# The delta stage of a decoder layer on one Trainium2 core: the state times k inside the scan, k computed an item ahead, the triangle before the spread

**Trace summary.** The page is one execution under the profiler, slowest core; times in us unless marked ns, Lnnn a source line. Parts: engine busy times, 40 slices in busy tenths (PEclk is TensorE's granted clock), DMA queues, the critical chain, the costliest instruction groups (busy, mean ns, idle before and its releaser), DMA issues. The chain is left out here.

```text
span 2889.8 us, 43917 instructions
## 1 busy us (share of the span) xinstructions
PE 2430.8 (84%) x13430; PEld 2031.7 (70%) x13431; DVE 1781.7 (62%) x2899; ACT 1052.4 (36%) x1865; POOL 1268.6 (44%) x1785
## 2 busy tenths in 40 slices
PE   6567879999999999999996995299999999999800
PEld 3456767877888787888865885288888888888700
DVE  1456666666667666666665776564466856466357
ACT  3323232333233323332321111264466746465222
POOL 1365544443434344334423554252356644355166
PEclk9789999999999999999998997599999999999955
DMA  8533444433243323352345442494689977688575
GB/s 340 209 105 117 164 133 154 155 137 137 89 161 135 139 84 138 135 198 96 126 188 179 147 145 103 160 364 176 239 307 382 345 293 277 251 323 312 209 272 208
DMA packets 250820, 566.06 MB, mean 196 GB/s; under 512 B 54956, under 2 KB 105396, under 8 KB 241332
## 3 DMA queue, kind: packets, MB, share of 16 engines
q1 hardware_dynamic: 226900, 480.25, 45.6%
q0 software_dynamic: 11808, 43.00, 4.4%
q10 hardware_dynamic: 11968, 41.03, 3.5%
HBM read 446.32 MB, written 117.88 MB: 195 GB/s over the span
## 5 line engine op out<-in xcount | busy, mean ns | idle before, releaser
L1251 PE MATMUL handed_pa<-handed_hm,handed_w_hi 128*128 128x512 f32 x2016 | 661.8, 410 | 2.3 <-ACT delta_conv_in L893 2.3
L2107 POOL TENSOR_TENSOR expert_down_lo<-expert_raw,expert_down_hi 128x1024 fp32r<-128x1024 f32 x128 | 329.1, 2602 | 203.2 <-ACT expert_down_hi L2143 203.2
L1251 PE MATMUL handed_pa<-handed_hm,handed_w_lo 128*128 128x512 f32 x1008 | 417.6, 414 | 0.0
L1251 PEld LDWEIGHTS handed_pa<-handed_hm,handed_w_hi 128*128 128x128 f32 x2016 | 361.4, 192 | 56.0 <-ACT delta_conv_in L893 3.0
L2200 DVE TENSOR_TENSOR expert_up_lo<-expert_raw,expert_up_hi 128x1024 fp32r<-128x1024 f32 x256 | 328.6, 1353 | 13.9 <-ACT expert_up_hi L2143 13.1
L908 ACT ACTIVATE delta_tanh<-delta_conv_acc 128x512 f32<-128x512 f32 x96 | 60.6, 631 | 591.2 <-DVE delta_conv_acc L1018 591.2
L1018 DVE SCALAR_TENSOR_TENSOR delta_conv_acc<-delta_conv_in,handed_conv_all,delta_conv_acc 128x512 f32<-128x512 f32 x288 | 263.7, 916 | 4.6
L2143 ACT CAST expert_up_hi<-expert_raw 128x1024 fp32r<-128x1024 f32 x256 | 246.9, 1063 | 53.1 <-DMA expert_raw<-in_w_up 53.1
L1251 PEld LDWEIGHTS handed_pa<-handed_hm,handed_w_lo 128*128 128x128 f32 x1008 | 191.4, 190 | 34.3
L1279 PE MATMUL delta_b<-delta_inv,delta_lower 128*128 128x128 f32 x768 | 124.9, 287 | 59.5 <-ACT delta_k_end L921 54.8
L2295 PE MATMUL expert_p_gate<-expert_up_hi,expert_x_hi 128*128 128x512 f32 x384 | 155.6, 405 | 13.2 <-DVE expert_x_lo L2206 10.0
(11 more groups left out here) (346 smaller groups left out, 5567.4 us busy)
## 6 DMA issues: line engine op xcount, KB each, us to landing
expert_raw<-in_w_gate SPq DMA_DIRECT2D x128, 512.0 KB, 7.1
expert_raw<-in_w_up SPq DMA_DIRECT2D x128, 512.0 KB, 8.4
expert_raw<-in_w_down SPq DMA_DIRECT2D x64, 1024.0 KB, 9.0
handed_w_hi<-w_split SPq DMA_DIRECT2D x24, 2048.0 KB, 7.8
handed_w_lo<-w_split SPq DMA_DIRECT2D x24, 2048.0 KB, 12.6
y_rows<-expert_y_out ACTq DMA_DIRECT2D x50, 512.0 KB, 6.5
handed_w_raw<-in_w_in SPq DMA_DIRECT2D x128, 128.0 KB, 2.6
w_split<-handed_w_hi SPq DMA_DIRECT2D x8, 2048.0 KB, 6.5
```

Source lines behind the costliest of these rows:

```text
L1251: last = nc.tensor.matmul(bank_of(c, i)[:], w[i % 2][:, k, c, :], hm[:, (i // KT) % 2, (0, 1, 0)[part], k, :], start=(n == 0), stop=(n == ...
L2107: nc.gpsimd.tensor_tensor(lo, raw[i][:, j, :], hi.bitcast(F32), ALU.subtract).then_inc(lo_made[i], 1)
```

**Timings so far.**

| | us |
|---|---|
| median of 3 runs | 2894.07 (2893.83 to 2895.73) |
| the profiled execution | 2891.48 |
| its span | 2889.8 |

**Reference program.**

```python
qkv = jax.nn.silu(causal_dwconv(qkv, conv_w))      # 4 taps
q, k = l2_normalize(q), l2_normalize(k)
beta = jax.nn.sigmoid(b)
lmat = jnp.einsum('bhnid,bhnjd->bhnij', kb, k) * decay * strict     # kb = k * beta
u = triangular_solve(lmat + eye, vb)                                # vb = v * beta
w = triangular_solve(lmat + eye, kb * jnp.exp(gc)[..., None])
qk = jnp.einsum('bhnid,bhnjd->bhnij', q, k) * decay
def step(S, xs):
    v_new = un - jnp.einsum('bhck,bhkv->bhcv', wn, S)
    o = (qn * exp(gn)) @ S + qkn @ v_new
    S = S * exp(g_last) + (kn * exp(g_last - gn)).T @ v_new
```

**Patch.** The scan takes over what w did. Per tile, TensorE multiplies k with the state (into bank b5), VectorE forms exp(g) times that minus v (`carried_values`), TensorE multiplies with the inverse, VectorE negates (`new_values`), TensorE makes the state's increment. So `k_beta`, the w matmuls and `w_neg` go. k has two buffers, and its silu for item i + 2 is made at the end of item i; the first tap is a scaled copy on ScalarE inside `evacuate`; the convolution has three accumulators. `scale_keys` stands ahead of `normalise_output` and `spread_inverse`. Pieces 0 and 1 of the weights are split on VectorE, `roots` follows `invert_base`, and the triangle of item 0 goes out and back on ScalarE's DMA queue. The fillers are dealt out anew: 7 instead of 13 at the end of an item.

```diff
-FILL_Q, FILL_K, FILL_MID, FILL_NEXT, FILL_W, FILL_V, FILL_S = 6, 12, 5, 4, 6, 5, 4
+FILL_Q, FILL_K, FILL_MID, FILL_NEXT, FILL_V, FILL_O, FILL_CARRY, FILL_NEW, FILL_STATE = 6, 12, 5, 4, 3, 4, 3, 4, 3
...
-        conv_acc = sb("conv_acc", [P, 2, QW])
+        conv_acc = sb("conv_acc", [P, 3, QW])
...
+        act_q, act_v = (sb(f"act_{n}", [P, QW]) for n in "qv")
+        act_k = [sb(f"act_k{i}", [P, QW]) for i in range(2)]
...
-        w_neg, v_new, o_norm, q_grown = expo, sq_k, v_beta, act_q
+        v_new, prod, o_norm, q_grown = sq_k, sq_k, o_out, act_q
...
-        ACC = (0, 1, 0)
+        IN = (0, 1, 0)
+        ACC = (0, 1, 2)
...
-            fetch_base(0)
...
                 if i + 2 < H:
-                    split_low(i + 2, 0)
-                    split_low(i + 2, 1)
-                roots(i)
-                if i + 2 < H:
                     split_low(i + 2, 2)
                     split_low(i + 2, 3)
                 if i + 1 < ITEMS:
                     invert_base(i + 1)
+                roots(i)
...
+                after(silu_done[c], i)
+                nc.scalar.activation(conv_acc[:, ACC[c], :], conv_in[:, a, 0:QW], ACT.Copy, scale=conv_all[:, i % H, c, 0:1]).then_inc(tap[0][c], 1)
...
+            def store_lower(i):
+                act.wait_ge(lower_done, i + 1)
+                act.dma_start(low_rows[0:P * QW].rearrange("(p w) -> p w", p=P), lower[i % 2][:]).then_inc(low_stored, 16)
...
             def front(i):
                 V = i + 1
+                act.wait_ge(expo_done, V)
+                after(attn_done, V - 1)
+                nc.scalar.activation(decay[:], expo[:], ACT.Exp).then_inc(decay_exp, 1)
                 act.wait_ge(k_tr, V)
                 after(o_ready, V - 2)
                 nc.scalar.activation(sq_k[:], b0[:], ACT.Square).then_inc(sq_k_done, 1)
-                act.wait_ge(expo_done, V)
-                after(attn_done, V - 1)
-                nc.scalar.activation(decay[:], expo[:], ACT.Exp).then_inc(decay_exp, 1)
-                after(w_mm, V - 2)
-                scale_tiles(k_beta[i % 2], b0, scal(i, EG), k_beta_done)
                 act.wait_ge(kend_done, V)
                 after(scan_s[QT - 1], V - 2)
...
+                tanh_half(i, Z_SLOT)
+                if i + 1 < ITEMS:
+                    front(i + 1)
+                take_transpose(i, 0)
                 if i + 2 < H:
                     split_high(i + 2, 0)
                     split_high(i + 2, 1)
-                if i + 1 < ITEMS:
-                    front(i + 1)
-                tanh_half(i, Z_SLOT)
-                take_transpose(i, 0)
+                take_transpose(i, 1)
+                tanh_half(i, V_SLOT)
                 if i + 2 < H:
                     split_high(i + 2, 2)
+                take_transpose(i, 2)
                 if i + 1 < ITEMS:
                     evacuate(i + 1, Q_SLOT)
-                take_transpose(i, 1)
                 if i + 2 < H:
                     split_high(i + 2, 3)
-                tanh_half(i, V_SLOT)
-                take_transpose(i, 2)
                 if i + 1 < ITEMS:
                     grow_row(i + 1)
-                act.wait_ge(w_mm, V)
-                act.wait_ge(decay_exp, min(V + 1, ITEMS))
-                nc.scalar.activation(w_neg[:], b5[:], ACT.Copy, scale=-1.0).then_inc(w_done, 1)
-                if i + 1 < ITEMS:
                     evacuate(i + 1, V_SLOT)
                     tanh_half(i + 1, Q_SLOT)
+                if i + 2 < ITEMS:
+                    evacuate(i + 2, K_SLOT)
+                for n in hm_pieces(i):
+                    split_hm_high(n)
                 act.wait_ge(o_ready, V)
                 act.wait_ge(sum_q_done, V)
                 nc.scalar.activation(sq_q[:], b3[:], ACT.Square).then_inc(o_sq, 1)
                 if i + 2 < ITEMS:
-                    evacuate(i + 2, K_SLOT)
-                for n in hm_pieces(i):
-                    split_hm_high(n)
-                if i + 2 < ITEMS:
                     tanh_half(i + 2, K_SLOT)
...
             front(0)
+            store_lower(0)
+            tanh_half(0, Q_SLOT)
             grow_row(0)
-            tanh_half(0, Q_SLOT)
             evacuate(0, V_SLOT)
+            load_lower(0)
...
+                dve.wait_ge(tap[j - 1][c], i + 1)
+                nc.vector.scalar_tensor_tensor(conv_acc[:, a, :], conv_in[:, IN[c], j:j + QW], conv_all[:, i % H, c, j:j + 1],
+                                               conv_acc[:, a, :], ALU.mult, ALU.add).then_inc(tap[j][c], 1)
+
+            def split_low(i, j):
...
                 if c == K_SLOT:
-                    after(kq_gram, i)
-                    after(kk_gram, i)
+                    after(scan_v[QT - 1], i - 1)
                 elif c == Q_SLOT:
                     after(scan_v[QT - 1], i)
...
+                dve.wait_ge(sum_k_done, min(i + 2, ITEMS))
...
+            def carried_values(i, t):
+                dve.wait_ge(scan_k[t], i + 1)
+                dve.wait_ge(v_beta_done, i + 1)
+                nc.vector.scalar_tensor_tensor(one(v_beta, t), one(b5, t), scal(i, EG)[:, t:t + 1], one(v_beta, t),
+                                               ALU.mult, ALU.subtract).then_inc(scan_u[t], 1)
...
-                nc.vector.tensor_copy(one(v_new, t), one(b0, t)).then_inc(scan_vs[t], 1)
+                nc.vector.tensor_scalar(one(v_new, t), one(b0, t), -1.0, None, ALU.mult).then_inc(scan_vs[t], 1)
...
-                spread_inverse(i)
                 if more:
-                    silu(i + 1, K_SLOT)
                     exponents(i + 1)
                 dve.wait_ge(kq_gram, V)
                 dve.wait_ge(decay_exp, V)
                 after(o_ready, V - 1)
                 masked_gram(attn, b4, attn_done)
+                if more:
+                    scale_keys(i + 1)
                 if i > 0:
                     normalise_output(i - 1)
-                if more:
-                    scale_keys(i + 1)
+                spread_inverse(i)
+                silu(i, Z_SLOT)
+                if i + 2 < H:
+                    split_low(i + 2, 0)
...
-                    if l == 0:
+                    if l < LEVELS - 1:
+                        convolve(i, V_SLOT, l + 1)
+                    else:
+                        silu(i, V_SLOT)
+                    update(i, l, 0)
+                    update(i, l, 1)
+                    if l == 0 and i + 2 < H:
+                        split_low(i + 2, 1)
+                    if l == 1:
+                        convolve(i, V_SLOT, 3)
+                dve.wait_ge(v_tr, V)
+                dve.wait_ge(root_done, V)
+                after(scan_v[QT - 1], V - 1)
+                nc.vector.tensor_tensor(tiles(v_beta), tiles(b2), per_tile(root[(i - 1) % 2][:, 1]), ALU.mult).then_inc(v_beta_done, 1)
+                dve.wait_ge(grow_done, V)
+                dve.wait_ge(kq_gram, V)
+                dve.wait_ge(q_tr, V)
+                nc.vector.tensor_tensor(q_grown[:], act_q[:], grow[:], ALU.mult).then_inc(q_grown_done, 1)
+                for t in range(QT):
+                    carried_values(i, t)
+                    if more and t < 2:
+                        convolve(i + 1, Q_SLOT, 1 + 2 * t)
+                    if ahead and t == 3:
+                        convolve(i + 2, K_SLOT, 1)
+                    if t == 2:
                         dve.wait_ge(sq_q_done, V)
                         nc.vector.tensor_reduce(sums[:, 0], tiles(sq_q), AX.X, ALU.add).then_inc(sum_q_done, 1)
-                        silu(i, Z_SLOT)
-                    elif l == 1:
-                        convolve(i, V_SLOT, 1)
-                    update(i, l, 0)
-                    update(i, l, 1)
-                    if l == 0:
+                    new_values(i, t)
+                    if t == 2:
                         dve.wait_ge(sum_q_done, V)
-                        after(root_done, V)
+                        dve.wait_ge(root_done, V)
                         nc.vector.tensor_scalar(norm_sq[:, 0], sums[:, 0], 0.25, 1e-6, ALU.mult, ALU.add).then_inc(norm_q_done, 1)
-                        convolve(i, V_SLOT, 0)
-                    elif l == 1:
-                        convolve(i, V_SLOT, 2)
-                        convolve(i, V_SLOT, 3)
-                        dve.wait_ge(grow_done, V)
-                        dve.wait_ge(kq_gram, V)
-                        dve.wait_ge(q_tr, V)
-                        nc.vector.tensor_tensor(q_grown[:], act_q[:], grow[:], ALU.mult).then_inc(q_grown_done, 1)
-                    elif l == 2:
-                        silu(i, V_SLOT)
-                dve.wait_ge(v_tr, V)
-                dve.wait_ge(root_done, V)
-                after(o_tr, V - 1)
-                after(scan_v[QT - 1], V - 1)
-                nc.vector.tensor_tensor(tiles(v_beta), tiles(b2), per_tile(root[(i - 1) % 2][:, 1]), ALU.mult).then_inc(v_beta_done, 1)
-                for t in range(QT):
-                    new_values(i, t)
-                    if more:
```

(41 more changed lines are left out.)

82 lines of the change are left out of this document (36 added, 46 removed).

**Outcome.** The kernel now needs 2.8% less time.

The changed kernel takes **2812.44 us** (median of 4 runs, 2811.71 to 2815.74) against 2893.95 (2891.89 to 2895.73) measured beside it: ratio 0.9721, 95% interval 0.9704 to 0.9738. The prediction was 2800, with 2765 to 2842 as its range. The profiled execution takes 2811.7 us, 79.8 less than the one of the kernel before, all of it ahead of the end of the delta stage. Three places carry it; the stretch from level 0 of item 30 to the end gives 1.2 back.

What follows compares the result with a forecast made beforehand. TensorE was taken as the bound, busy 1186 of 1304 us. Start 23, split items 15 and steady items 56 sum to 94 us: 2891.5 becomes 2797.5, with the median 2.6 above, 2800; range 2765 to 2842.

Steps and rivals of the forecast that it cites:

- TensorE's work: TensorE's matmuls, fillers and transposes per item: 37.9 us before, 37.0 after w's four matmuls (0.9) go.
- The steady wait: Items 6 to 30: TensorE at level 0 waits 1.6 us for the spread, no longer for k_end.
- P + 8.4: Level 0's start in steady items, counted from P, the start of q's transposes; it was 10.0 behind them before.
- the 0.2 for the silu of q: At P, the start of q's transposes, TensorE waits some 0.2 us, with 7 fillers covering VectorE's silu of q.
- The term of 56: Gain over 24 steady items: 38.8 us each instead of 41.2 gives 58, less 2 for split input slices.
- The third hop: Scan: the added TensorE-VectorE exchange per tile fits with 0.3 us slack per answer, 3.4 a tile, at no extra cost.
- The start, 23 us: Item 0's triangle on ScalarE's own queue, with nothing ahead, brings level 0 to 146 us instead of 169.
- The bound of 11: Start: if ScalarE's store lands only after the 8 MB, level 0 comes at about 158.5, gaining 11 us.
- The split items, 15 us: Items 0 to 5, level 0 of item 0 to that of item 6: 286 us instead of 300.3.
- The loop through piece 0: Split items: piece 0's landing, level 0, splits, inversion, stores, next piece 0 set a 46 us pace, 48 with low clock.
- the first (11 and 1 in place of 23 and 15): Rival: start and split items give almost nothing, the steady 56 stays, 2826 us; chance 0.20.
- The other three: Rivals: more comes, 2760, chance 0.13; wait for k only changes name, 2832, 0.12; slower, three hops exposed, 0.04.

Runs made afterwards that it cites:

- stores behind: Changed kernel with the four stores of split weights moved behind the way back of item 0's inverted blocks on SyncE's queue: 2806.60 us, 0.9705 against the kernel before.
- taps behind: Changed kernel with the three taps of k moved from the scan to behind its end: 2918.90 us, ratio 1.0089 against the kernel before.
- pieces first: Changed kernel with loads of pieces 0 and 1 ahead of the split stores on SyncE's queue: 2788.67 us, ratio 0.9649 against the kernel before.

**Why the prediction was nearly right, step by step.**

- **TensorE's work.** Predicted 37.9 and 37.0 an item, measured 38.56 and 37.36 busy. The size of one was off: what went was 1.2, not the 0.9 of w's four matmuls. No run takes w out alone, so the other 0.3 stay open.
- **The steady wait.** Predicted: level 0 at P + 8.4, a wait of 1.6, named `delta_inv`, and VectorE idle 1.4 behind `attn`. Measured 8.36, 1.33 and 1.24; the 0.2 for the silu of q did not show. Both orders of the spread and the late taps confirm the chain. The term of 56 came out at 56.5, in part by luck: item 12, from which the 10.0 was read, is one of the 14 with a colliding slice; without one level 0 mostly came 8.9 behind the transposes of q. The sum set out from the mean of 41.2, so it took in the collision without naming it. The work saved was 0.3 more than predicted and the new wait 0.3 less, while items 6 to 8 took 39.7 to 40.2.
- **The third hop.** Predicted 3.4 a tile and slack of 0.3 per answer; measured 3.43, and a filler could go from each hop. In the last item the sum was right, although its tiles take 2.73 instead of 2.03: from its level 0 to the end of the stage it takes 29.4 us, 29.9 before. What gives 1.2 back stands ahead of that and was in no step: level 0 of item 31 waits for the spread, which now stands behind `attn` and the normalisation (it waited for nothing before).

```profile
1411.34 0.71 PE L1292 MATMUL delta_b<-delta_inv,delta_lower 128*128 128x128 f32 x4 [2.47 <-DVE delta_inv L1041]
```

- **The start, 23 us: this step failed.** It is 10.8 of the 14.2 us between the forecast for the profiled execution, 2797.5, and the measured 2811.7. It said that a queue of its own has nothing ahead of it. For the store that held in part, 10.4 us instead of 21.4; for the loads back it did not. Two queues do not mean two sets of DMA engines: 8 MB on the other queue held up both ways (10.4 and 11.9 us; 4.8 and 2.8 without them, in "stores behind"). A second link was missing: VectorE's wait for `load_cum(1)` would have kept level 0 at about 149.6, so even a fast triangle was worth some 19.5 us and not 23 (an estimate from the row at 142.87). The bound of 11 was right. The Trainium skill's rule (DMA: Bandwidth & Descriptors, Issuing engines are not separate DMA queues), cited in the prediction, stood for that 11; the 12.2, of which the queue gave 2.8, are near it. By its sentence that a second issuing engine saves only the time of issuing, the store would not have landed sooner; it landed at 130.0 instead of 141.6, and here the measurement decides. The same page (Queues, rings and completion order) says that each engine takes turns between the queues it has work for, a packet at a time; the store's 10.4 agree with that.
- **The split items, 15 us.** Measured 12.2. From second product to second product an item takes 48.3 (predicted 48), with a wait of 4.5 to 6.9 there in items 1 to 5 (predicted near 6), and the clock at 0.50 for 3.1 to 5.6 us behind it, some 2 us lost (predicted 2.5). In item 0 the second product comes 6.0 behind level 0, not 4.8. The prediction's own terms give 286 against 300.3, 14.3 and not 15. The loop through piece 0 was right; that its piece lies behind 4 MB of stores was in the sum, but not read as something to change. Missing was the wait for GpSimd's low part of piece 3 ahead of k's projection, 1.6 to 2.1 in each of six items. As I read it, it did not add to the loop: TensorE waits there for a link of the loop itself. No run shows it alone, but "taps behind", with 2.5 us more ahead of level 0, left items 1 to 5 at 47.4 to 47.8: the loop swallows what comes earlier in it.
- **The rivals.** Of the first (11 and 1 in place of 23 and 15) half came true. The other three are out.

**What to carry to other kernels.**

When an engine waits in the middle of a dependence chain, put there whatever else it must do anyway; 'important things first' cost 1 us an item here, and the order was right only where the next engine had run dry. Order DMAs on a shared set of engines by who waits for them: in items 1 to 5 nothing waited for the stores of 4 MB, and a 1 MB load behind them set the pace. And before you move an instruction ahead, list all that releases it: two of these experiments moved it past one of two releasers and gained little or nothing. Look as well at what GpSimd does beside VectorE's longest instructions: here moving the taps away from it was worth about 1 us an item, unforeseen.

**What was not expected of the hardware.**

- Four loads of 8 KB took 4.19 us to issue and 11.9 us to arrive on a queue of ScalarE that held nothing else, while SyncE's queue moved 8 MB; 1.42 and 2.8 without them.
- VectorE's product of q with the grown row (L1179) took 2.40 us instead of 0.68 while GpSimd split a piece, and four exponents 2.07 instead of 1.11.
- After a wait of 3.8 us TensorE's granted clock was near the low level for some 5.7 us, so a wait of 2.5 us more cost 5. Waits of 1.3 us left it at 1.0. Between these the wait alone does not tell: behind 1.95 us it fell for about 3.4 us in three items of "pieces first" and stayed at 1.0 in a fourth; behind 2.9 it fell in four items of "taps behind" and stayed in six.
- Taking 11 fillers out of the scan and putting them in one row made TensorE 0.2 to 0.3 us busier in an item; the cause is open.
